# Sample tokens' paged attention in plain fp32: 32 query rows to a column tile, four key blocks side by side with a maximum each, joined once at the end

## The edit

Sample attention keeps plain fp32 operands, so nothing is split. For each batch and head, `qb` holds 32 query rows (4 heads by 8, zero but for the head's own 8), and the scores of a batch are made only when all its 16 pages are turned and copied into `KT`: key block j (pages j, j+4, j+8, j+12) goes to PSUM partitions 32j to 32j+31 of bank 2, one column tile of 32 for each of four blocks, and the four heads add up in it. Each of the 4 x 32 rows takes its own maximum; exponentials and sums are then per block. Values of page 4s + j go to column tile j of bank 3 in the same way. The output of a batch stays unscaled in `osum`; after the last batch, maxima and sums of all batches are turned, the blocks' weights and denominators are worked out at once, and eight 128 x 128 products with a `spread` matrix add the four blocks and the two softmaxes into rows for all 32 tokens, which are normed and turned. The prompt's heads are turned ahead of the sample attention. All key pages are loaded by SP, all value pages by POOL; key slots are given back when their pages are turned. `w_bs1` and `w_ba0` are loaded ahead of the attention, and the first expert chunks wait for the last value product. The loops over batches are written out on PE, ACT and DVE.

```diff
@@ RING
+RING += [(f"K{s}", s, 4, NB, 0) for s in range(4)]
-RING += [(f"K{s}", s, 4, NB) for s in range(4)] + [(f"V{s}", 4 + s, 0 if s in V_BY_POOL else 4, NB) for s in range(4)]
@@ sync
-            with sp.Fori(0, NB - 1) as b:
-                pages_of(sp, "K", ck, b + 1, (0, 1, 2))
-                pages_of(sp, "V", cv, b, V_BY_SP)
-                pages_of(sp, "K", ck, b + 1, (3,))
+            with sp.Fori(0, NB - 1) as b:
+                for s in range(4):
+                    sp.wait_ge(k_turned, b * NPG + (4 * s + 4))
+                    pages_of(sp, ck, b + 1, s, s, loaded[s])
...
                 if n < NSLOT:
                     sp.wait_ge(freed[s], _uses[s])
+                    sp.wait_ge(v_used, NB * 4)
@@ scalar
+            def keys_copy(i, pg):
+                act.wait_ge(k_turned, i * NPG + pg + 1)
+                if i and pg == 0:
+                    act.wait_ge(s_score, i)
+                nc.scalar.activation(KT[:, pg, :, :], psum[:, pg % 2, :].rearrange("p (h c) -> p h c", h=H),
+                                     ACT.Copy).then_inc(k_copied, 1)
+
+            def exps(i):
+                act.wait_ge(s_max, i + 1)
+                nc.scalar.activation(En, snew[:, i, :], ACT.Exp, scale=SCALE, bias=nbias[0:32, i % 2:i % 2 + 1],
+                                     accum_out=lnew[:, i:i + 1])
+                nc.scalar.activation(E, psum[:, 2, :], ACT.Exp, scale=SCALE, bias=nbias[:, i % 2:i % 2 + 1],
+                                     accum_out=lall[:, i:i + 1]).then_inc(s_exp, 1)
...
+            for i in range(NB):
+                for pg in range(NPG):
+                    keys_copy(i, pg)
+                    if i and pg == 1:
+                        exps(i - 1)
+                    if i and pg == 3:
+                        exps_copy(i - 1)
             exps(NB - 1)
+            exps_copy(NB - 1)
             for i in range(4):
                 nc.scalar.activation(sg[:, i, :], job(ACT_JOB["glu"] + i)[:, 0:T], ACT.Sigmoid,
                                      bias=vecT[:, 24 + i:25 + i]).then_inc(act_done, 1)
+            act.wait_ge(s_dif, 1)
+            nc.scalar.activation(wT, mT, ACT.Exp, scale=SCALE).then_inc(s_wexp, 1)
+            act.wait_ge(s_of, 1)
+            step(nc.scalar.activation(osq, psum[:, 7, 0:DV], ACT.Square, accum_out=srms[:, 0:1]))
+            nc.scalar.activation(srms[:, 1:2], srms[:, 0:1], ACT.Sqrt, scale=1.0 / DV, bias=epsc[:, :]).then_inc(s_orms, 1)
@@ gpsimd
-            with pool.Fori(0, NB) as j:
-                pages_of(pool, "V", cv, j, V_BY_POOL)
+            for s in range(4):
+                pages_of(pool, cv, 0, s, 4 + s, s_v[s])
+            with pool.Fori(0, NB - 1) as b:
+                for s in range(4):
+                    pool.wait_ge(v_used, b * 4 + (s + 1))
+                    pages_of(pool, cv, b + 1, s, 4 + s, s_v[s])
@@ tensor
+            def scores(i):
+                pe.wait_ge(k_copied, (i + 1) * NPG)
+                if i:
+                    pe.wait_ge(s_eTc, i)
+                for h in range(H):
+                    for j in range(4):
+                        last = mm(psum[32 * j:32 * j + 32, 2, :], qb[:, i, h, :], KT[:, j::4, h, :], h == 0, h == H - 1)
+                last.then_inc(s_score, 1)
+
+            def exps_turn(i):
+                pe.wait_ge(s_exp, i + 1)
+                if i:
+                    pe.wait_ge(s_osum, i)
+                tr(psum[0:32, 3, 0:32], En, 32)
+                for s in range(4):
+                    last = tr(psum[:, 2, s * P:(s + 1) * P], E[:, s * P:(s + 1) * P])
+                last.then_inc(s_eT, 1)
+
+            def values(i, s):
+                if s == 0:
+                    pe.wait_ge(s_eTc, i + 1)
+                pe.wait_ge(s_v[s], i * 64 + 64)
+                for j in range(4):
+                    last = mm(psum[32 * j:32 * j + 32, 3, :], eT[:, s, 32 * j:32 * j + 32], ring[:, 4 + s, j * 512:(j + 1) * 512],
+                              s == 0, s == 3 and j > 0)
+                last.then_inc(v_used, 1)
+                if s == 3:
+                    mm(psum[0:32, 3, :], EnT, vt[0:NSMP, 2, :], False, True).then_inc(s_pvd, 1)
...
+            V_AT = {6: 0, 8: 1, 10: 2, 12: 3}
+            for i in range(NB):
+                for pg in range(NPG):
+                    keys_turn(i, pg)
+                    if i and pg == 3:
+                        exps_turn(i - 1)
+                    if i and pg in V_AT:
+                        values(i - 1, V_AT[pg])
+                scores(i)
...
+            pe.wait_ge(s_spread, 1)
+            for i in range(NB):
+                last = mm(psum[:, 7, 0:DV], spread[:, i * P:(i + 1) * P], osum[:, i, :], i == 0, i == NB - 1)
@@ vector
+            def batch_max(i):
+                v.wait_ge(s_score, i + 1)
+                step(nc.vector.tensor_reduce(mall[:, i:i + 1], psum[:, 2, :], AX.X, ALU.max))
+                step(TT(mall[0:32, i:i + 1], mall[0:32, i:i + 1], mnew[:, i:i + 1], ALU.max))
+                if i >= 2:
+                    v.wait_ge(s_exp, i - 1)
+                TS(nbias[:, i % 2:i % 2 + 1], mall[:, i:i + 1], -SCALE, None, ALU.mult).then_inc(s_max, 1)
+
+            def batch_out(i):
+                v.wait_ge(s_pvd, i + 1)
+                o = tmp2.rearrange("p (h d) -> p h d", h=H)
+                step(TT(o, psum[:, 3, :].rearrange("p (h d) -> p h d", h=H), bc(C("own"), 2, [P, H, DV]), ALU.mult))
+                v.sem_inc(s_osum, 1)
+                step(nc.vector.tensor_reduce(osum[:, i, :], o.rearrange("p h d -> p d h"), AX.X, ALU.add))
...
```

More of the change, by code:

```diff
@@ L1136, in _ @@
-            pe.wait_ge(s_pvr, 2)
-            pe.wait_ge(act_done, ACT_JOB["glu"])
-            pe.wait_ge(dve_done, DVE_JOB["oS"])
-            pe.wait_ge(s_newkv, 1)
-            batch(0, None)
-            with pe.Fori(1, NB) as i:
-                batch(i, pe.snap(i - 1))
-            pe.wait_ge(s_ex, NB)
-            pe.wait_ge(s_do, NB - 1)
-            exps_turn()
-            for pg in range(NPG):
-                values(NB - 1, pg)
-            new_values()
-            pe.wait_ge(s_oS, NB)
@@ new lines, in _ @@
+            pe.wait_ge(s_qb, 1)
+            b = dbank()
+            for i in range(NB):
+                for h in range(H):
+                    last = mm(b[0:32, i * NSMP:(i + 1) * NSMP], qb[:, i, h, :], kT[:, h, SEQ:T], h == 0, h == H - 1)
+            last.then_inc(dve_full, 1)
+            pe.wait_ge(act_done, ACT_JOB["glu"])
+            for t, (t0, n) in enumerate(TILES[:2]):
+                pe.wait_ge(s_ln, t + 1)
+                b = dbank()
+                for h in range(H):
+                    last = tr(b[:, h * n:(h + 1) * n], ot[0:n, t, h * P:(h + 1) * P], n)
+                last.then_inc(dve_full, 1)
@@ L1154, in _ @@
+            V_AT = {6: 0, 8: 1, 10: 2, 12: 3}
+            for i in range(NB):
+                for pg in range(NPG):
+                    keys_turn(i, pg)
[4 more added lines that the diff above has]
+                scores(i)
+            exps_turn(NB - 1)
+            for s in range(4):
+                values(NB - 1, s)
+            pe.wait_ge(s_l, 1)
             b = dbank()
-            for h in range(H):
-                last = tr(b[0:NSMP, h * P:(h + 1) * P], oTs[:, h, :])
@@ L1736, in _ @@
+            step(ins)
+            v.sem_inc(s_qb, 1)
+            v.wait_ge(s_kvout, 96)
+            v.wait_ge(s_pvr, 2)
+            head_norm(0, 128)
+            head_norm(1, 128)
+            step(TT(snew, job("new", 0)[0:32, 0:NB * NSMP].rearrange("p (b k) -> p b k", b=NB),
+                    C("newmask", 32).rearrange("p (b k) -> p b k", b=NB), ALU.add))
             v.sem_inc(dve_done, 1)
-            head_norm(2, NSMP)
-            for t, (t0, n) in enumerate(TILES):
+            step(nc.vector.tensor_reduce(mnew, snew, AX.X, ALU.max))
@@ new lines, in _ @@
+            v.wait_ge(dve_done, DVE_JOB["ml"])
+            step(nc.vector.memset(spread, 0.0))
+            v.wait_ge(s_exp, NB)
+            step(TT(lall[0:32, :], lall[0:32, :], lnew, ALU.add))
+            v.sem_inc(s_l, 1)
+            batch_out(NB - 1)
+            b = job("ml", 0)
+            bm, bl = (b[0:NB, i * P:(i + 1) * P].rearrange("p (j r) -> p j r", j=4) for i in range(2))
+            v.wait_ge(s_eTc, NB)
+            v.wait_ge(s_pvd, NB)
+            step(nc.vector.tensor_reduce(top, bm.rearrange("p j r -> p r j"), AX.X, ALU.max))
@@ new lines, in _ @@
+            TT(mT, bm, top.unsqueeze(1).to_broadcast([NB, 4, 32]), ALU.subtract).then_inc(s_dif, 1)
+            v.wait_ge(s_wexp, 1)
+            step(TT(lT, bl, wT, ALU.mult))
+            v.sem_inc(dve_done, 1)
+            step(nc.vector.tensor_reduce(tot, lT.rearrange("p j r -> p r j"), AX.X, ALU.add))
+            inverse(tot, tot)
+            second = tot.rearrange("p (h c q) -> p h c q", h=H, c=2)[:, :, 1, :]
+            step(TS(second, second, sc[0:NB, 11:12], None, ALU.mult))
```

(10 more changed lines are left out.)

403 lines of the change are left out of this document (93 added, 310 removed).

## The program it belongs to

```python
def diff_attend(q, q_pos, k_segs, v_segs, kpos_segs, lam):
    scale = HEAD_DIM ** -0.5
    scores = []
    for k, kp in zip(k_segs, kpos_segs):
        s = jnp.einsum('bqhcd,bkhcd->bhcqk', q, k, preferred_element_type=jnp.float32) * scale
        causal = kp[None, :] <= q_pos[:, None]
        scores.append(jnp.where(causal[None, None, None], s, NEG_INF))
    p = jax.nn.softmax(jnp.concatenate(scores, axis=-1), axis=-1)
    w = p[:, :, 0] - lam * p[:, :, 1]
    ...
```

## Where the time went without the edit

| | us |
|---|---|
| median of three runs | 1794.6 (1793.24 to 1797.31) |
| the profiled execution's own time | 1794.52 |
| its span, first to last instruction | 1792.5 |
| PE busy | 1519.5 (85%) |
| DVE busy | 593.9 (33%) |
| ACT busy | 371.9 (21%) |
| DMA, mean over the span | 299 GB/s |

### One profiled run, no edit

One profiled execution on the slowest core, in us unless ns is written; L12 is line 12 of the kernel. 1 busy time (PEld: TensorE's weight loads), 2 busy tenths in 40 slices (PEclk: granted clock), 3 DMA queues, 4 the chain that ended last, 5 costly groups with the idle time before them and its releaser, 6 DMA issues.

```text
span 1792.5 us, 19395 instructions
## 1 busy us (share of the span) xinstructions
PE 1519.5 (85%) x6579; PEld 718.0 (40%) x6579; DVE 593.9 (33%) x1166; ACT 371.9 (21%) x705; POOL 83.7 (5%) x151
## 2 busy tenths in 40 slices
PE   5977755888888897999999999999999999988880
PEld 4455534666665645333333323232332323222230
DVE  1487776888878316010101010101010110101004
ACT  1123224677776101000000000000000000000001
POOL 0000000001100000000000000000000000000002
PEclk9988876989988895899999999999999999999975
DMA  9410060787876423599999999999999999999944
GB/s 380 94 80 1 0 229 9 245 253 232 257 250 211 168 118 115 221 412 417 419 416 418 418 417 418 417 419 416 420 416 419 417 418 418 418 417 417 417 200 138
DMA packets 128690, 536.17 MB, mean 299 GB/s; under 512 B 20657, under 2 KB 21394, under 8 KB 92786
## 3 DMA queue, kind: packets, MB, share of 16 engines
q1 hardware_dynamic: 106914, 493.00, 69.5%
q0 software_dynamic: 10800, 34.87, 6.0%
q10 hardware_dynamic: 10912, 7.41, 1.3%
HBM read 519.36 MB, written 15.88 MB: 299 GB/s over the span
## 4 chain that ended last, share of the span: by engine, by line
PE 46%; DMA 33%; DVE 14%; issue 4%; ACT 2%; SPq 0%; DVEq 0%; POOLq 0%; POOL 0%; ACTq 0%
PE psum L896 41%; DMA ring<-in_w_gate_up 31%; PE psum L899 5%; DMA ring<-in_w_in 1%; DMA ring<-in_w_down 1%; DVE keys_low L1643 1%; DVE values_low L1647 1%; DVE ring L1654 1%; DVE ring L1529 1%; DVE arena L1897 1%; DVE ring L1530 1%; DMA ring<-expert_rows,rowi 0%; DVE arena L1509 0%; DVE ring L1507 0%; DVE ring L1524 0%
## 5 line engine op out<-in xcount | busy, mean ns | idle before, releaser
L896 PE MATMUL psum<-ring,arena 128*64 128x512 f32 (+3 forms) x3472 | 840.4, 601 | 76.1 <-DMA ring<-in_w_down 31.8
L896 PEld LDWEIGHTS psum<-ring,arena 128*64 128x64 f32 (+2 forms) x3472 | 256.7, 141 | 615.0 <-issue 433.7
L896 PE MATMUL psum<-arena 128*128 128x256 f32 (+8 forms) x798 | 286.4, 492 | 40.8 <-ACT ring L604 29.9
L1848 DVE TENSOR_SCALAR arena<-psum 128x256 f32<-128x256 f32 x66 | 24.9, 419 | 702.6 <-PE psum L896 702.6
L896 PEld LDWEIGHTS psum<-arena 128*128 128x128 f32 (+3 forms) x798 | 144.6, 217 | 186.8 <-issue 133.1
L896 PE MATMUL psum<-arena,ring 128*128 128x288 f32 x480 | 125.0, 424 | 7.4 <-DVE arena L1397 3.5
L899 PE MATMUL psum<-cst,ring 128*128 128x128 f32 (+1 forms) x640 | 93.5, 297 | 35.4 <-DVE keys_low L1643 21.7
L896 PEld LDWEIGHTS psum<-arena,ring 128*128 128x128 f32 x480 | 95.6, 200 | 35.7 <-DVE arena L1397 3.6
L899 PEld LDWEIGHTS psum<-cst,ring 128*128 128x128 f32 (+1 forms) x640 | 77.9, 158 | 50.3 <-DVE keys_low L1643 28.3
L899 PE MATMUL psum<-cst,arena 128*128 128x128 f32 (+3 forms) x319 | 54.2, 301 | 41.3 <-DVE arena L1383 14.1
L1643 DVE TENSOR_TENSOR keys_low<-psum,keys_high 128x512 fp32r<-128x512 f32 x128 | 82.1, 679 | 20.2 <-ACT keys_high L665 19.6
(11 more groups left out here) (244 smaller groups left out, 903.4 us busy)
## 6 DMA issues: line engine op xcount, KB each, us to landing
ring<-in_w_gate_up SPq DMA_DIRECT2D x264, 1024.0 KB, 20.9
ring<-in_w_down SPq DMA_DIRECT2D x132, 1024.0 KB, 25.9
ring<-in_cache_k SPq DMA_DIRECT2D x128, 256.0 KB, 3.0
ring<-in_cache_v POOLq DMA_DIRECT2D x64, 256.0 KB, 4.2
ring<-in_cache_v SPq DMA_DIRECT2D x64, 256.0 KB, 3.0
expert_rows<-arena POOLq DMA_DIRECT2D x66, 128.0 KB, 6.0
ring<-in_w_in SPq DMA_DIRECT2D x8, 1024.0 KB, 16.3
ring<-in_w_gate SPq DMA_DIRECT2D x8, 1024.0 KB, 18.0
```

What stands on the lines that cost most here:

```text
L896: return nc.tensor.matmul(out, lhsT=a, rhs=b, start=start, stop=stop, skip_group_check=True)
L1848: ins = TS(gg[:, b * 256:b * 256 + 256], gu[:, b, 0::2], LIMIT, None, ALU.min)
```

## Timing with the edit

Faster: a run takes 4.5% less time than it did.

The changed kernel takes 1713.9 us against 1794.2 (medians of four runs each): ratio 0.955, 95% interval 0.9535 to 0.9568, 80 us less. The forecast was 1700, with a range of 1680 to 1738. The profiled execution took 1714.37 us, its span is 1712.8.

The account below looks back on a forecast made before the run. Three engines handing attention pages to each other were taken as the bound, any saving passing to the expert stage whole. The rebuilt 299.85 us stretch summed to 205.3, 94.5 less: 1794.5 to 1700 us, range 1680 to 1738.

Parts of the forecast that it names:

- the gain is handed on: Ahead of the branch products: whatever is saved there shortens the whole time, as all behind keeps its order; 94.5 us less.
- the start: Ahead of the first key page: memset, small copies and eight transposes of the prompt's heads make it 1.2 us later.
- the tail: From the last scores to the glu matmuls: 10 us, with the last value pages perhaps 1 us late.
- the batches: Sample attention after the first batch: seven at 22.5 us, 157.5 us in all; PE, POOL and DMA within 3 us.
- PE's own 21.5: PE's time in one batch: 17.3 us of work plus handoffs, about 21.5 us, or 20 if the maximum's chain hides.
- The maximum's chain: Maximum, two exponentials and turn after a batch's scores: some 1.5 us that the first four pages do not cover.
- The upper bound of 26.6: One batch's 8.39 MB at 315 GB/s, from today's 246 GB/s at DMA share 0.78; slower-pages rival, 1725 us, chance 0.22.
- the price of packed products: Score and value products on four column strips: 0.11 us a record, 3.5 us each for 32 records a batch.
- The estimate made from it: By the skill's packing ratio, scores and values cost 4.6 us each, 2.2 a batch more; about 1710 us in all.
- the clock in the batches: PE's clock in sample attention: 1.00 in most of a batch, with a dip in half the batches priced inside 22.5 us.
- the rival at 1.2 GHz: Page-turning transposes keep PE at 1.2 GHz: 35 us a batch, 1810 us in all; chance 0.05.
- the join: Between the glu and branch products: exposed sigmoid, exponential, two table loads, spread products, norm and glu multiply, 12 us with handoffs.

Follow-up runs that it names:

- the runs of the tail: Against the changed kernel: SP loads half the last batch's value pages, 1702.7 us; or SP's w_ba1 and w_out loads wait for the last value product, 1707.0 us.

## Review

### Why the prediction was right, and which terms were wrong

**Right: that the gain is handed on.** 77.6 of the 79.7 us lie ahead of the branch products. Behind them only 2.1 were gained, and the expert stage ran at 418 GB/s as before:

```profile
900.00:1600.00 700.00, 646.51 (x2638) 207.80 (x2640) 71.74 (x166) 52.70 (x87) 23.77 (x46) 1.00 1.02 418
```

**The range** held, but partly by luck. Its upper end stood for pages that take 26.6 us a batch, and batches came out quicker than forecast; the 14 us over the forecast are from the start and the tail, which no rival prices.

**Right within 5 us: the batches.** I took 22.5 us from the DMA's slower window, 372 GB/s; the engines held 387 over whole batches, within the 372 to 394 of the earlier trace rows, and 21.86 came out. That PE alone would be some 2 us quicker is shown by the run with every second value page; that the DMA engines are what holds it rests on that run with POOL's waits and the flat 387 GB/s. PE's own 21.5 was too high: its work was right (17.8 busy against 17.3), but the hand-offs are 1.9 us and not 4.2. The maximum's chain hides behind the first four pages but for 0.29 us, the low end that I had named (20). The upper bound of 26.6, from a share of 1.00, was no real one: the share goes to 1.04 and the rate with it.

**Right: the price of packed products.** Scores take 3.64 us where 3.5 was forecast. 32 records of 0.43 alone would be 13.8, so the four strips give 3.8. The Trainium skill (TensorE: Matmul & The Clock Gate, Part 3: Packing small matmuls) states 3.07 for four row strips; the trace does not agree with that for these column strips. The estimate made from it (13.8 / 3.07 = 4.5, where I wrote 4.6, and 1710 in all) lies nearer to the result than mine, but not for its reason: the score products, a term that it raises, came out near my price. Values took 4 x 1.06 = 4.2, 0.7 more than I gave them. They stand four at a time between page turns, which may be why: in one piece, in the run with the pages split, they took 3.64.

**Right: the clock in the batches.** 1.00 in most of them, with page turning in every one, so the rival at 1.2 GHz fell. The first pages are transposes alone, and the granted clock rose inside them (busy by stretch, columns as above):

```profile
312.00:314.00 2.00, 2.00 (x10) 1.62 (x9) 0.36 (x1) 1.23 (x3) 0.00 (x0) 0.50 0.00 0
...
316.00:318.00 2.00, 1.71 (x15) 1.32 (x13) 0.00 (x0) 1.42 (x4) 0.00 (x0) 1.00 0.70 208
```

The Trainium skill (TensorE: Matmul & The Clock Gate, Part 4: PE-mode transpose) says that transposes do not bring the full clock; the trace does not agree here either, with 0.50 and then 1.00.

**Wrong: the start.** "First page 1.2 us later" costed the memset, copies and transposes, and 1.7 us is what is left without the three moved loads. It gave ACT's issues no time: the router's bias, 2.29 us before, takes 8.72 now, and moving the three loads gives back 5.8. The change puts 16 value pages instead of 8 and two weights ahead of the attention, which keep the DMA engines full to about 279 us where they had been idle from 270; that they are what stretches the issue was not tested. I had listed the queues SP and POOL and not ACT's.

**Wrong: the tail**, the largest miss. "The last value pages perhaps 1 us late" was 7.1 us of waits. The step that failed looked at POOL's 19.7 us of issuing as a rate, which fits a batch, and not as a latency, which the last batch shows: nothing follows it that hides it. And it did not ask what SP does once its keys are out, which is 4 MB of weights beside the last pages. The lower clock, 0.64 over the tail, made another 4.3 us (the last eight value records took 1.93 instead of 1.07) and lengthened the glu, whose 2.2 us are gone (8.03) in the run with the pages split. It first fell ahead of the waits for pages, so they are not its only cause.

**Near: the join.** 13.4 where I had 12; its steps came as listed, with both table loads. The spread products took 3.6 us instead of 2.7, since PE had idled at 511 to 516 and its clock was 0.57.

### What to carry to other kernels

A pipeline's last round has no neighbour that hides its loads: work out its latency from the moment the buffers come free, through the issuing queue, to the landing, and not from the rate. A load is not free because its queue is idle: here the last value page took 8.04 us to land beside 4 MB of weights and at most 3.3 without them, and ACT stood 8.72 us on one issue. And work between two stages is best read for what does not need it: the branch products could start 11 us earlier by order alone.

### What the runs showed that I had not expected

Value pages of 64 partitions moved half the bytes, yet the DMA engines stayed at a share of 1.06 with 293 GB/s instead of 387, since the whole key pages beside them took half as long again (74% of the engines' time instead of 50), and batches did not shorten. Why is not settled.

The Trainium skill (DMA: Bandwidth & Descriptors, Specifications) gives some 358 GB/s as one core's limit, half of a stack's 716 between two cores. Here one core ran, and its batches moved 386 to 387 and its expert stage 418, so the trace does not agree with it as a limit of a core that runs alone.

Issued strip by strip, products still overlap, on 20 moments where 32 would be serial and 8 are reached going round.

In the last batch POOL leaves a gap of 3.24 us between its first and second page (3.22 and 3.14 in the runs of the tail), though its slot is free; without it the last page would go out some 2.5 us earlier. Its cause was not tried.
